# Key silu and query copy ahead of the decay exponentials in a gated-DeltaNet head loop

### Which function is being tuned?

```python
qkv = jax.nn.silu(causal_depthwise_conv(qkv, conv_qkv_w)).astype(jnp.float32)   # 4 taps
...
q = l2norm(q) * (dk ** -0.5)
k = l2norm(k)
...
diff = g[..., :, None] - g[..., None, :]
decay = jnp.where(causal, jnp.exp(jnp.where(causal, diff, 0.0)), 0.0)
a = jnp.where(strict, jnp.einsum('bhnik,bhnjk->bhnij', k_beta, k) * decay, 0.0)
...
intra = jnp.einsum('bhnik,bhnjk->bhnij', q, k) * decay
```

### Which lines change?

ScalarE: `start_keys` takes the copy of the query's first half as a function. Behind the split of the next weight, the key's silu comes first, then this copy, then the two exponentials; before, it was exponentials, silu, copy. VectorE: the split of the weight's low part no longer waits behind the mask, and the mask of the decays stands between the third and the fourth tap of the query's first half. A wait for those four taps is added ahead of the key products.

```diff
-            def start_keys(h):
+            def start_keys(h, evac_query):
 
                 split_w_hi(act, "head", h, 0)
+                act.wait_ge(k_conv, 8 * h + 8)
+                act.activation(qk[:, 1], qk[:, 1], ACT.Silu).then_inc(silu_done, 1)
+                evac_query()
                 act.wait_ge(q_dec_done, past(h))
                 for n in range(2):
                     act.wait_ge(decay_mm, 2 * h + n + 1)
                     act.activation(decay[:, 4 * n:4 * n + 4].rearrange("p t i -> p (t i)"), ps[:, 5 + n], ACT.Exp)\
                        .then_inc(decay_exp, 1)
-                act.wait_ge(k_conv, 8 * h + 8)
-                act.activation(qk[:, 1], qk[:, 1], ACT.Silu).then_inc(silu_done, 1)
...
-            start_keys(0)
-            evac_conv("first", 0, 1, 0, 0)
+            start_keys(0, lambda: evac_conv("first", 0, 1, 0, 0))
...
-                start_keys(h + 1)
-                evac_conv("head", h, 4, 0, 0)
+                start_keys(h + 1, lambda: evac_conv("head", h, 4, 0, 0))
...
-            def conv_half(h, n, slot, dst, half, steps, tile):
+            def conv_half(h, n, slot, dst, half, steps, tile, ahead_of_last=lambda: None):
 
                 dve.wait_ge(bank_free, 2 + 2 * tile + half + 1)
                 for t in range(QKV_TAPS):
+                    if t == QKV_TAPS - 1:
+                        ahead_of_last()
                     conv_tap(h, n, slot, dst, half, steps, t)
...
-            def start_keys(h):
+            def mask_decay(h):
 
                 dve.wait_ge(decay_exp, 2 * h + 2)
                 dve.tensor_tensor(decay[:], decay[:], incl[:, None, :].to_broadcast([P, TT, P]), ALU.mult)
-                split_w_lo(dve, "head", h, 0)
...
-            start_keys(0)
-            conv_half(0, 0, 0, qk[:, 0], 0, q_conv, 1)
+            split_w_lo(dve, "head", 0, 0)
+            conv_half(0, 0, 0, qk[:, 0], 0, q_conv, 1, lambda: mask_decay(0))
+            dve.wait_ge(q_conv, 4)
             key_products(0)
...
-                start_keys(h + 1)
-                conv_half(h + 1, 0, 0, qk[:, 0], 0, q_conv, head_tile(h, 4))
+                split_w_lo(dve, "head", h + 1, 0)
+                conv_half(h + 1, 0, 0, qk[:, 0], 0, q_conv, head_tile(h, 4), lambda: mask_decay(h + 1))
+                dve.wait_ge(q_conv, 8 * (h + 1) + 4)
                 key_products(h + 1)
```

### What did one profiled run look like?

How to read it: one execution, slowest core, us unless ns; L and a number is a source line. 1 busy time by engine, 2 the same in 40 slices (tenths; PEclk the granted TensorE clock), 3 DMA queues, 4 the chain that set the end, 5 groups by cost and what they waited for, 6 DMA issues and landing times.

```text
span 2065.1 us, 29132 instructions
## 1 busy us (share of the span) xinstructions
PE 1987.0 (96%) x10068; PEld 1659.2 (80%) x10068; DVE 1355.3 (66%) x1997; ACT 949.5 (46%) x1291; POOL 166.0 (8%) x113
## 2 busy tenths in 40 slices
PE   4999999999999999999999999996999999999985
PEld 4788888888888888888888887885888888888862
DVE  6545453112757658476584735567999999999976
ACT  5211111111453525435254344213788787878762
POOL 0000000000000000000000000000222222222200
PEclk6999999999999999999999999997999999999997
DMA  8142423223212112121121469536999999999955
GB/s 304 54 135 72 142 71 113 66 73 96 49 43 77 53 46 69 51 78 53 46 69 41 136 199 301 176 118 253 365 375 384 381 381 385 381 388 387 395 209 228
DMA packets 210632, 373.95 MB, mean 181 GB/s; under 512 B 43173, under 2 KB 155670, under 8 KB 184982
## 3 DMA queue, kind: packets, MB, share of 16 engines
q1 hardware_dynamic: 191766, 321.82, 44.8%
q10 hardware_dynamic: 9600, 34.66, 4.4%
q0 software_dynamic: 9216, 16.80, 2.1%
HBM read 341.16 MB, written 48.85 MB: 189 GB/s over the span
## 4 chain that ended last, share of the span: by engine, by line
PE 90%; DVE 3%; ACT 3%; issue 2%; DMA 2%; ACTq 0%; SPq 0%; POOLq 0%; DVEq 0%
PE ps L684 45%; PE ps L2642 17%; PE ps L2680 8%; PE ps L2539 4%; PE ps L2432 1%; PE ps L2427 1%; PE ps L2628 1%; PE ps L2395 1%; PE ps L2442 1%; PE ps L2472 1%; PE ps L2486 1%; PE ps L2351 1%; PE ps L2376 1%; PE ps L2664 1%; PE ps L2475 1%
## 5 line engine op out<-in xcount | busy, mean ns | idle before, releaser
L584 DVE TENSOR_TENSOR mw_lo<-mw_raw,mw_hi 128x2048 fp32r<-128x2048 f32 x192 | 437.0, 2289 | 48.9 <-ACT mw_hi L579 48.7
L684 PE MATMUL ps<-h_hi,w_lo 128*128 128x512 f32 x1152 | 463.5, 402 | 2.3 <-DVE h_lo L1483 2.3
L684 PE MATMUL ps<-h_hi,w_hi 128*128 128x512 f32 x1152 | 449.9, 391 | 0.0
L684 PE MATMUL ps<-h_lo,w_hi 128*128 128x512 f32 x1152 | 449.1, 390 | 0.0
L579 ACT ACTIVATE mw_hi<-mw_raw 128x2048 fp32r<-128x2048 f32 x192 | 368.1, 1919 | 117.1 <-PE ps L2642 67.4
L684 PEld LDWEIGHTS ps<-h_hi,w_hi 128*128 128x128 f32 x1152 | 216.5, 188 | 46.2
L684 PEld LDWEIGHTS ps<-h_hi,w_lo 128*128 128x128 f32 x1152 | 217.2, 189 | 42.4 <-issue 2.4
L684 PEld LDWEIGHTS ps<-h_lo,w_hi 128*128 128x128 f32 x1152 | 217.3, 189 | 39.2
L2642 PE MATMUL ps<-mw_hi,xT_lo 128*128 128x512 f32 x512 | 204.1, 399 | 3.3 <-DVE xT_lo L2088 3.0
L645 DVE TENSOR_TENSOR w_lo<-w_raw,w_hi 128x1024 fp32r<-128x1024 f32 x88 | 107.5, 1221 | 144.3 <-ACT w_hi L640 142.4
L2642 PE MATMUL ps<-mw_hi,xT_hi 128*128 128x512 f32 x512 | 201.1, 393 | 0.0
(11 more groups left out here) (385 smaller groups left out, 3182.6 us busy)
## 6 DMA issues: line engine op xcount, KB each, us to landing
mw_raw<-in_w_dram SPq DMA_DIRECT2D x192, 1024.0 KB, 8.7
w_raw<-in_w_in_dram SPq DMA_DIRECT2D x72, 512.0 KB, 4.2
ada_b<-in_w_ada_dram SPq DMA_DIRECT2D x8, 2048.0 KB, 7.9
y_t<-y_d SPq DMA_DIRECT2D x8, 1024.0 KB, 10.0
ada_sc<-in_w_ada_dram SPq DMA_DIRECT2D x4, 1024.0 KB, 8.8
w_raw<-in_w_proj_b_dram SPq DMA_DIRECT2D x8, 512.0 KB, 3.7
merged_b_d<-sc_y ACTq DMA_DIRECT2D x8, 512.0 KB, 2.6
grow<-grow_d SPq DMA_DIRECT2D x8, 512.0 KB, 4.8
```

What stands on the lines that cost most here:

```text
L584: dve.tensor_tensor(mw_lo[off % NSPLIT][:], mw_raw[off % NRAW][:], mw_hi[off % NSPLIT][:], ALU.subtract).then_inc(mw_lo_done, 1)
L684: last = pe.matmul(dst, lhs[:, s, k], rhs[:, k, cols], start=(k == 0 and part == 0), stop=(k == KD - 1 and part == 2))
```

### How fast was the old version?

| what | value |
|---|---|
| median of three runs | 2068.14 us (2065.89 to 2069.39) |
| the profiled execution, its own time | 2066.91 us |
| its span in the profile | 2065.1 us |
| TensorE (PE) busy | 1987.0 us, 96% |
| VectorE (DVE) busy | 1355.3 us, 66% |
| ScalarE (ACT) busy | 949.5 us, 46% |
| PE in the chain that ended last | 90% |
| waits of PE for the key's silu (L1154), seven in all | 1.3 us |
| one turn of the head loop, 866 to 953 us: PE busy, granted clock | 86.78 of 87.00 us, 1.00 |

### What did the forecast say?

TensorE was taken to bound the kernel in the heads; 8.3 us for seven loop turns plus 2.9 us for the first head made 11.2 us over 2068.1, so 2079.2 us, range 2072.5 to 2082.5.

### Did it help?

New time over old: 1.0063, so slower.

The changed kernel takes 2081.09 us (median of six runs, 2079.24 to 2083.36) against 2068.1 us before: a ratio of 1.0063, with a 95% interval of 1.005 to 1.0076. It is slower by 13.0 us. The profiled execution has a span of 2079.2 us, 14.1 us more than before.

What follows compares the result with a forecast made beforehand.

Steps and rivals of the forecast that it cites:

- the load goes behind the copy, for the copy needs no table of its own: ScalarE, heads: exponential table load (1.28 us) expected after the query copy, so copy, load and exponentials run in series.
- the other way: ScalarE loads the exponential table ahead of the copy, during the projection wait: about 2068.5 us; within 0.2% had chance 0.13.
- 1.2 us a turn, 8.3 us in seven: Loop turns: TensorE's key transposes start about 1.2 us later, square sums covering only part of ScalarE's series; 8.3 us.
- 2.9 us in the first head: First head: no square sums stand in between, so transposes start near 526.0 instead of 523.1, about 2.9 us more.
- VectorE's part fits into the same wait: VectorE: the mask between the taps fits into the wait, and the query's earlier taps gain nothing; no time added.
- ScalarE's norms of the key come under a microsecond later and are covered: ScalarE, heads: key norms come under a microsecond later, which the next projections should cover.
- a wait of 0.18 us a turn could be won at best, 1.3 us in all: Loop turns, table loaded ahead of the copy: exponentials end near 957.6 and TensorE's 0.18 us waits go.
- the way to the other side: Table loaded ahead of the copy: first head loses some 1.6 us; about 2068.5 us, or 2066.8 with it covered; within 0.2%: 0.13.

### Why was the prediction right, and which term was too small?

The forecast was 2079.2 us, slower by 11 us; measured were 2081.09 us, slower by 13.0 us.

*The main cause.* The change puts a copy that waits for TensorE's projection ahead of the decay exponentials, and the exponentials' table load goes behind that copy. So copy (0.60 us), load (1.28 us) and exponentials (1.09 us) run in series after the projection, with only the sums of squares to cover them, and TensorE idles 1.45 us ahead of the key's transposes in each of seven turns, and 3.08 us in the first head; before it was 0.18 us a turn. Shown by two runs: with the copy put back behind the exponentials and all else kept, the kernel took 2065.24 us, 0.13% under the kernel before; and with the copy left ahead but the table loaded earlier, by a one-column exponential during ScalarE's wait, it took 2066.98 us, level with the kernel before (interval of the ratio 0.9989 to 1.0008). So in the turns neither the copy's place nor the load alone makes the loss; the load standing behind the copy does. In the first head the copy's place alone still cost 1.60 us in the second of these runs, since there no sums of squares stand between projection and transposes.

*The step "the load goes behind the copy, for the copy needs no table of its own"* was the one on which the forecast hung, since with the load ahead of the copy the time would have been within 0.2%. It held: in a turn of the changed kernel the load starts at 966.48, where the copy ends at 966.46. The price of the other way was about right too: 2068.5 us was forecast with the load ahead, and the run that put it there took 2066.98. The Trainium skill, on the page "ScalarE: Activation LUTs", says that the compiler places the load right before the activation that needs it (section "Step-by-step: what each stage is for"), and that copies are in every set (section "Table sets: the hidden batching unit"). Both agree with these rows. The same page gives 1283 ns for a load and about 1380 ns for a drain with every switch (section "What ACT_TABLE_LOAD costs"). The 1.28 us agree; of the drain nothing is seen here, since the load starts 0.02 us after the copy's end and the exponentials 0.01 us after the load's, and the measurement decides. With a drain in the series, as an estimate from that page, the wait of 1.45 us would have been some 1.4 us longer.

*The step "1.2 us a turn, 8.3 us in seven"*, by which the transposes start later in the loop, was right: the rows give 1.27 us a turn, and with the first head's order put back and the loop as changed, the kernel took 2076.64 us, 8.8 us over before (interval 5.6 to 12.4 us). The 955.67 that the step took for the projection's end is the start of the sums of squares; the projection's last matmul starts at 955.44 and has its modelled end at 955.83. The sum is not touched by it: it set the copy at 955.9, 0.2 us after the sums' start, and the copy of the changed kernel does start 0.20 us after them.

*The step "2.9 us in the first head"* was too small, and here most of the missing 2 us lies. The idle time was as forecast (3.08 us, and the transposes start 3.28 us later, of which 0.30 us came from ahead of the change). What was left out, and so put at nothing, is what happened to TensorE's clock behind it: behind the 3.08 us the granted clock fell to half, and the key's transposes and products took 4.27 us instead of 2.61. The 1.66 us belong to the first head's price, which is then about 4.6 us and not 2.9; in the run with the first head's order put back the clock stayed at 1.00, and the time fell by 4.5 us.

*The step "VectorE's part fits into the same wait"* held: with VectorE's old order and the rest of the change the ratio to before was 1.0062 (1.0045 to 1.0079), against 1.0063. So did the step that ScalarE's norms of the key come under a microsecond later and are covered: they start 5.66 us after the start of the sums of squares, before 4.96, and no wait of TensorE for them is shown.

*The step "a wait of 0.18 us a turn could be won at best, 1.3 us in all"*, part of the way to the other side, was too small. With silu first, then the exponentials, and the copy last, the wait vanished, and the time from the sums of squares to the transposes fell by 0.35 us a turn: the gap that the trace showed began at the modelled end of the matmuls ahead of it, and the next ones can begin before that end.

### What carries over to other kernels?

When an operation that waits for another engine is moved ahead on an engine that works in order, as ScalarE does in these traces, everything behind it starts later; count what then runs in series after that wait, table loads included, and compare it with what the waiting engine still has to do meanwhile. In these runs a table load stood right ahead of the first operation that needed it, so a tiny call of the same function in the idle time ahead moved the load there (14 us less than the changed order without it). A saved table load is worth nothing when what stands behind it then waits for something else: the seven saved loads came with 13.0 us lost when the copy stood ahead of the exponentials, and with 2.6 us gained when it stood behind them.

### What did the runs show of the hardware that was not expected?

Behind 3.08 us in which TensorE had nothing to do, the granted clock of the changed kernel fell to half (1.2 GHz): it was 0.50 from 527.80 to 529.00 us, and 1.00 again from 531.00 us on. This happened in both runs that had the gap. In the other, with VectorE's order of before and ScalarE's as changed, the gap was 3.09 us and the fall came later, with the transposes still at full rate and the products behind them slow:

```profile
526.80:528.00 1.20, 1.11 (x10) 1.12 (x11) 1.14 (x1) 0.45 (x4) 0.00 (x0) 1.00 0.00 0
528.00:530.00 2.00, 2.00 (x12) 2.00 (x12) 1.97 (x4) 1.98 (x15) 0.00 (x0) 0.52 0.00 0
```

In both, the first head took 4.6 us more than before, the gap included. The gaps of 1.45 us in the turns, and of 1.7 us in the first head of the run with the early table load, left the clock at 1.00.
